# A macaron decoder layer on eight cores: channel mixer steps of single tiles laid between the token mixers' steps

## The diff under test

Of the first channel mixer, tiles 0, 1 and 2 stay joint. Tile 3 of the first channel mixer, and tiles 0 and 1 of the second, are now done alone, each as a run of steps `gx` (a gate and up column of one tile) and `dx` (a down column of one tile), and this run is woven with the steps of the token mixers. Tiles 2 and 3 of the second channel mixer stay joint, after the token mixers. A single tile has its own weight loads; `gx` computes SiLU on ACT as tanh and with one more DVE operation. Where before the token mixers were woven tile by tile, their steps are now long runs over all tiles (`low`, `gated`, `cross`, `att`, `merge`, `normed`). The wait that the planner weighs gets a pseudo-random addend from a table of seeds, one for each 40 turns. The sum of squares of a norm is now added up on DVE to one tile (7 additions) and summed over partitions by one matmul; before there were 4 additions and 4 matmuls. The weights of the token mixers' tile 0 are loaded from the f32 originals rather than from the converted copy, and the conversions are spread over more loads. Buffers were rearranged to hold this, and both channel mixers' down sums share `hS`.

```diff
-NS = 4
-CLOSING = (0, 3, 1, 2)
-OPENING = (2, 3, 0, 1)
+WIDE = ((0, 6), (6, 6), (12, 6), (18, 4))
+JOINT = {1: (0, 1, 2), 2: (2, 3)}
+CLOSING = (0, 1, 2)
...
 def norm_steps(w, t):
-    return [("sq", w, t, p) for p in range(4)] + [("on", w, t)] + [("nm", w, t, c) for c in range(8)]
+    return [("sq", w, t, c) for c in range(8)] + [("on", w, t)] + [("nm", w, t, c) for c in range(8)]
...
+def wide_steps(f, t):
+
+    o = []
+    for s, (base, ns) in enumerate(WIDE):
+        o += [("gx", f, j, t) for j in range(base, base + ns)]
+        o += [("dx", f, s, c, t) for c in range(8)]
+    return o
...
-def mixer_steps(pace, out, begun):
-
-    att = []
+def mixer_steps(pace):
+
+    low, gated, cross, att, merge, normed = [], [], [], [], [], []
     for t in range(NT):
...
+        low += proj_steps(t) + query_steps(t, range(8))
+        gated += gates_steps(t) + chunk_steps(t)
+        cross += cross_steps(t)
+        att += attention_steps(t)
+        merge += merge_steps(t) + out_steps(t)
+        normed += norm_steps("n", t)
+    fill = wide_steps(1, 3) + wide_steps(2, 0) + wide_steps(2, 1)
+    closed = norm_steps("u", 3) + norm_steps("z", 0) + norm_steps("z", 1)
+    g, d, n = closing_runs(1, "u", CLOSING)
+    first = [r[:m] for r, m in ((low, 28), (gated, 11), (cross, 8))]
+    _, n, _, own = pace.weave([g], [n], [d], first, until=2)
+    gone = set(pace.order)
+    low, gated, cross = ([x for x in r if x not in gone] for r in (low, gated, cross))
+    pace.weave([n + att], [low, gated, cross], [merge[:-2], normed[:-17]], [fill, closed])
+    pace.weave([merge[-2:], normed[-17:]], [[("gu", 2, j, 2) for j in range(4)]])
...
+    def transfer(self, b, n, moved):
+
+        if n < NRING:
+            return moved, 0.0
+        wide = from_f32(b)
+        end = max(self.freed.get(self.loads[n - NRING], NEVER) if n - NRING < len(self.loads) else NEVER, moved) + (3.1 if wide else 1.6)
+        return end, end + (2.8 if wide else 2.2)
...
     def rank(self, s, progress, main, i):
-        return max(self.begin(s) - self.free[0], SLACK), progress - (LEAD if main else 0.0) - (0.0 if cost(s) else LIGHT), i
+        seed = SEEDS[min(self.turn // SEGMENT, len(SEEDS) - 1)]
+        a, b = ((seed * (self.turn * 31 + i * 7 + k) * 2654435761 >> 7) % 1024 / 1024 for k in (1, 2))
+        wait = max(self.begin(s) - self.free[0], SLACK)
+        return wait + WAIT_SHARE * a, progress + PROGRESS_SHARE * b * (seed > 0) - (LEAD if main else 0.0) - (0.0 if cost(s) else LIGHT), i
...
+            elif k == "gx":
+                act.wait_ge(*after("g", s))
+                silu_free(s)
+                e.activation(out=silu_at(s), in_=ps(s, "g"), func=AF.Tanh, scale=0.5).then_inc(ACT, 1)
...
+            elif k == "gx":
+                f, j, t = s[1:]
+                dve.wait_ge(*after("tanh", s))
+                stt(silu_at(s), silu_at(s), 1.0, ps(s, "g"), ALU.add, ALU.mult).then_inc(DVE, 1)
+                dve.wait_ge(*after("u", s))
+                dve.wait_ge(*after("m", s))
+                tt(a_at(f, t, j - WIDE_OF[j]), silu_at(s), ps(s, "u"), ALU.mult).then_inc(DVE, 1)
...
             elif k == "on":
-                sums = norm_places(*s[1:])[1]
                 pe.wait_ge(*empty(s, "o"))
-                for p in range(4):
-                    pe.wait_ge(*after("s", ("sq", *s[1:], p)))
-                    i = e.matmul(ps(s, "o"), lhsT=ones[:], rhs=sums[p], start=p == 0, stop=p == 3)
-                i.then_inc(PE, 1)
+                pe.wait_ge(*after("s", ("sq", *s[1:], 7)))
+                e.matmul(ps(s, "o"), lhsT=ones[:], rhs=whole_sum(*s[1:]), start=True, stop=True).then_inc(PE, 1)
```

More of the change, by code:

```diff
@@ L60, in joint @@
         for j in range(base, base + ns):
-            for t in range(NT):
+            for t in JOINT[f]:
                 pace.put(("gu", f, j, t))
@@ L338, in begin @@
             t = max(t, self.ready.get(n, NEVER))
-        n = len(self.loads)
+        if s in DELAY:
+            n, after = DELAY[s]
+            t = max(t, self.ready.get(n, NEVER) + after)
+        n, moved = len(self.loads), self.moved
         for b in blocks(s):
             if b not in self.left:
-                if n >= NRING:
-                    t = max(t, self.freed.get(self.loads[n - NRING], NEVER) + 5.0)
+                moved, landing = self.transfer(b, n, moved)
+                t = max(t, landing)
                 n += 1
@@ L433, in ffn2_steps @@
+    gone = set(pace.order)
+    low, gated, cross = ([x for x in r if x not in gone] for r in (low, gated, cross))
+    pace.weave([n + att], [low, gated, cross], [merge[:-2], normed[:-17]], [fill, closed])
+    pace.weave([merge[-2:], normed[-17:]], [[("gu", 2, j, 2) for j in range(4)]])
+def ffn2_steps(pace):
+    pace.weave([[("gu", 2, j, 3) for j in range(4)]], [[x for t in JOINT[2] for x in down_steps(2, 0, t)]])
     joint(pace, 2, [])
-    g, d, n = closing_runs(2, "z", range(NT))
-    pace.weave([g], [n[:31]], [d[:24]])
+    g, d, n = closing_runs(2, "z", JOINT[2])
+    pace.weave([g], [n[:9]], [d[:8]])
@@ L664, in blocks, with from_f32 @@
     return []
+def from_f32(block):
+    return block[0] in ("gu", "dn", "xw", "gx", "dx") or block[1] == 0
 PLAN = plan()
@@ L777, in build_program @@
     P = sb("P", [128, 3, TT], F32)
-    Rr = [sb(f"R{i}", [128, TT], F32) for i in range(2)]
+    F = [sb(f"F{i}", [128, TT], F32) for i in range(2)]
     cs = sb("cs", [128, 2 * TT], F32)
     ga = sb("ga", [128, TT], BF16)
-    root0 = sb("root0", [128, TT], F32)
     wa2 = sb("wa2s", [128, 256], BF16)
@@ L811, in build_program @@
     spilled = [semaphore(f"spilled{t}") for t in range(NT)]
-    res_in = [semaphore(f"res_in{i}") for i in range(3)]
-    res_out = [semaphore(f"res_out{i}") for i in range(3)]
+    xs_in = [semaphore(f"xs_in{i}") for i in range(4)]
+    res_in = [semaphore(f"res_in{i}") for i in range(8)]
+    res_out = [semaphore(f"res_out{i}") for i in range(8)]
     krope_in = semaphore("krope_in")
@@ L931, in norm_places, with whole_sum @@
     def norm_places(w, t):
-        if w == "n" and t < 3:
-            ring_, sums, root = gT, accs, (root0[:], Rr[1][:], X[8][:])[t]
-        elif w == "n":
-            ring_, sums, root = (X[6][:], X[7][:]), (M[:, 0, :], M[:, 1, :]), X[4][:]
-        elif w == "u":
-            ring_, sums, root = [P[:, i, :] for i in range(3)], (Rr[0][:], Rr[1][:]), P[:, 2, :]
-        else:
-            ring_, sums, root = [X[i][:] for i in ((6, 7, 8) if w == "x" else (6, 7, 4, 5))], (Rr[0][:], Rr[1][:]), X[8][:]
-        return ring_, [half(sums[i // 2], i % 2) for i in range(4)], root
+        if w == "n":
+            return (X[0][:], X[1][:]), X[2][:], X[8][:]
+        if (w, t) in FILL_NORMS:
+            return (F[0][:], F[1][:]), aF[:, 4:6, :].rearrange("p a n -> p (a n)").bitcast(F32), F[0][:]
+        if w == "u":
+            return (P[:, 0, :], P[:, 1, :]), P[:, 2, :], P[:, 2, :]
+        return (X[6][:], X[7][:]), X[8][:], X[8][:]
+    def whole_sum(w, t):
+        return half(norm_places(w, t)[0][0], 0)
     def norm_from(w, t, c):
-        return h_at(1 if w in ("x", "u") else 2, t, c)
+        if (w, t) == ("x", 3):
+            return X[c % 4][:]
+        return res_at(t, c) if w == "n" else h_at(1 if w in ("x", "u") else 2, t, c)
     def norm_to(w, t, c):
@@ L986, in down_weights, with wide_weights @@
         return [w[:, (c // 2) % 2, j, (c % 2) * 128:(c % 2 + 1) * 128] for j in range(ns)]
+    def wide_weights(f, part, t, c):
+        base, ns = WIDE[part]
+        w = ring[PLACE["dx", f, part, t, c // 2] % NRING][:, 0:256 * ns].rearrange("p (j n) -> p j n", j=ns)
+        return [w[:, j, c % 2 * 128:(c % 2 + 1) * 128] for j in range(ns)]
     def tensor(pe, e):
@@ L1005, in tensor @@
                          stop=c == 7).then_inc(PE, 1)
-            elif k in ("gw", "gu"):
+            elif k in ("gw", "gu", "gx"):
                 f, j, t = (1, *s[1:]) if k == "gw" else s[1:]
-                block = ("gu", f, j)
+                block = blocks(s)[0]
                 w = weights(block, 2048, 16)
@@ L1030, in tensor @@
                                             *(() if f == 1 and t < 2 and base + j < 3 else (f,)), base + j, t)))
-                    i = e.matmul(ps(s, "y"), lhsT=w[j], rhs=a_at(t, j), start=j == 0, stop=j == ns - 1)
+                    i = e.matmul(ps(s, "y"), lhsT=w[j], rhs=a_at(f, t, j), start=j == 0, stop=j == ns - 1)
+                i.then_inc(PE, 1)
+            elif k == "dx":
+                f, part, c, t = s[1:]
+                base, ns = WIDE[part]
+                pe.wait_ge(*landed(blocks(s)[0]))
+                pe.wait_ge(*empty(s, "y"))
+                w = wide_weights(f, part, t, c)
+                for j in range(ns):
+                    pe.wait_ge(*after("a", ("gx", f, base + j, t)))
+                    i = e.matmul(ps(s, "y"), lhsT=w[j], rhs=a_at(f, t, j), start=j == 0, stop=j == ns - 1)
                 i.then_inc(PE, 1)
             elif k == "on":
```

(155 more changed lines are left out.)

471 lines of the change are left out of this document (232 added, 239 removed).

## The computation

```python
def _swiglu(x, wg, wu, wd):
    return (jax.nn.silu(x @ wg) * (x @ wu)) @ wd          # D_MODEL 1024, D_FF 2816

def _mixer(h, mem, positions, ...):
    u = _rmsnorm(h, mix_norm)
    z = u @ w_in
    cq, ckv, krope, gq, gk, gv, ga, gr, xq, gz = _split_cols(z, IN_WIDTHS)
    o_mla = _mla(cq, ckv, krope, positions, ...) @ mla_w_o      # causal attention, 8 heads
    o_gla = _gla(gq, gk, gv, ga, gr, ...) @ gla_w_o             # chunks of 64, a running state
    o_x = _cross(xq, _rmsnorm(mem, mem_norm), x_w_kv) @ x_w_o   # 256 memory tokens
    gates = jax.nn.sigmoid(gz.reshape(B, S, N_BRANCH, D) + gate_bias)
    merged = gates[:, :, 0] * o_mla + gates[:, :, 1] * o_gla + gates[:, :, 2] * o_x
    return merged @ w_out

h = h + 0.5 * _swiglu(_rmsnorm(h, ffn1_norm[l]), ffn1_wg[l], ffn1_wu[l], ffn1_wd[l])
h = h + _mixer(h, mem, positions, ...)
h = h + 0.5 * _swiglu(_rmsnorm(h, ffn2_norm[l]), ffn2_wg[l], ffn2_wu[l], ffn2_wd[l])
return _rmsnorm(h, final_norm)
```

## Where the time went without the edit

| | us |
|---|---|
| median of 3 runs | 1766.6 (1765.9 to 1767.34) |
| the profiled execution's own time | 1767.55 |
| its span on the slowest core (core 4) | 1766.5 |
| spans of the eight cores | 1751.5 to 1766.5 |

### One profiled run, no edit

How to read it: one execution, slowest core, us unless ns; L and a number is a source line. 1 busy time by engine, 2 the same in 40 slices (tenths; PEclk the granted TensorE clock), 3 DMA queues, 4 the chain that set the end, 5 groups by cost and what they waited for, 6 DMA issues and landing times.

```text
span 1766.5 us, 25488 instructions; the slowest of 8 cores (1751.5 to 1766.5 us)
## 1 busy us (share of the span) xinstructions
PE 1639.3 (93%) x7680; PEld 741.0 (42%) x7680; DVE 907.7 (51%) x1554; ACT 735.0 (42%) x1189; POOL 114.4 (6%) x205
## 2 busy tenths in 40 slices
PE   5999999999997778989999998989989999999996
PEld 2344444444443333434344443434444444444443
DVE  4754673425676544466455543334565253343567
ACT  4311112110465757876778777854220101101034
POOL 0021101000010000002000100010000000000000
PEclk9999999999998989999999999999999999999998
DMA  8459999941243132346233713246624222212113
GB/s 208 99 68 118 131 125 130 120 80 37 108 151 127 49 117 75 105 128 210 92 102 128 222 50 106 91 168 215 149 96 67 48 48 37 42 26 48 25 49 143
DMA packets 57795, 182.63 MB, mean 103 GB/s; under 512 B 7040, under 2 KB 11392, under 8 KB 57216
## 3 DMA queue, kind: packets, MB, share of 16 engines
q0 software_dynamic: 24992, 83.83, 27.6%
q1 hardware_dynamic: 32672, 97.18, 16.7%
HBM read 210.28 MB, written 41.68 MB: 143 GB/s over the span
## 4 chain that ended last, share of the span: by engine, by line
PE 82%; issue 5%; ACT 5%; DMA 4%; DVE 3%; ACTq 0%; DVEq 0%; POOL 0%; SPq 0%; POOLq 0%
PE ps_all L1020 33%; PE ps_all L993 23%; PE ps_all L1031 16%; PE ps_all L1122 3%; PE ps_all L1109 3%; PE ps_all L1130 1%; DMA hS<-spill 1%; ACT P L1383 1%; DMA B<-X 1%; PE ps_all L1038 1%; DVE B L1487 1%; ACT hS L1463 1%; ACT L1247 1%; ACT X L1247 0%; DVE X L1484 0%
## 5 line engine op out<-in xcount | busy, mean ns | idle before, releaser
L1020 PE MATMUL ps_all<-B,ring 128*128 128x512 bf16 x1664 | 370.1, 381 | 5.7 <-DVE B L1487 5.6
L1280 ACT ACTIVATE X<-ps_all 128x512 f32<-128x512 f32 x166 | 99.0, 596 | 637.9 <-PE ps_all L1020 629.1
L993 PE MATMUL ps_all<-nt,ring 128*128 128x512 bf16 x1344 | 322.2, 387 | 5.7 <-DVE hS L1487 2.8
L1484 DVE TENSOR_TENSOR oa<-X,ps_all 128x512 bf16<-128x512 f32 x166 | 114.0, 688 | 387.3 <-PE ps_all L1020 360.9
L1031 PE MATMUL ps_all<-oa,ring 128*128 128x512 bf16 x1376 | 302.3, 379 | 5.4 <-DVE oa L1484 3.0
L1020 PEld LDWEIGHTS ps_all<-B,ring 128*128 128x128 bf16 x1664 | 163.1, 98 | 204.7 <-issue 13.3
L1020 PE MATMUL ps_all<-nt,ring 128*128 128x512 bf16 x1056 | 233.0, 379 | 2.9 <-DVE nt L1487 2.9
L1031 PEld LDWEIGHTS ps_all<-oa,ring 128*128 128x128 bf16 x1376 | 134.1, 98 | 169.0 <-issue 8.5
L993 PEld LDWEIGHTS ps_all<-nt,ring 128*128 128x128 bf16 x1344 | 131.8, 99 | 165.3 <-issue 21.2
L1383 ACT ACTIVATE P<-ps_all 128x512 bf16<-128x512 f32 (+1 forms) x288 | 149.8, 574 | 59.7 <-PE ps_all L1109 48.4
L1487 DVE SCALAR_TENSOR_TENSOR hS<-ps_all,hS 128x512 f32<-128x512 f32 x216 | 143.1, 689 | 42.6 <-DMA hS<-spill 17.6
(11 more groups left out here) (213 smaller groups left out, 1398.5 us busy)
## 6 DMA issues: line engine op xcount, KB each, us to landing
ring<-wb SPq DMA_DIRECT2D x112, 512.0 KB, 4.5
wb<-wm POOLq DMA_DIRECT2D x28, 512.0 KB, 50.3
ring<-wb SPq DMA_DIRECT2D x48, 256.0 KB, 3.7
ring<-f1g POOLq DMA_DIRECT2D x22, 512.0 KB, 19.8
ring<-f2g POOLq DMA_DIRECT2D x22, 512.0 KB, 5.3
hS<-spill POOLq DMA_DIRECT2D x24, 256.0 KB, 4.2
spill<-hS POOLq DMA_DIRECT2D x24, 256.0 KB, 3.1
hS<-x SPq DMA_DIRECT2D x8, 512.0 KB, 9.6
```

The costliest lines, as they stand in the source:

```text
L993: i = e.matmul(out, lhsT=w[:, k, col:col + 128], rhs=source(k), start=k == 0, stop=k == nk - 1)
L1020: i = e.matmul(ps(s, name), lhsT=w[:, o + c, :], rhs=source, start=c == 0, stop=c == 7)
L1280: e.activation(out=silu_at(s), in_=ps(s, "g"), func=AF.Silu).then_inc(ACT, 1)
L1484: return e.tensor_tensor(out=out, in0=a, in1=b, op=op)
```

## A guess before measuring

PE was taken to bound the kernel, idle only in the token mixers. 1766.6 - 50 (idle) - 15 (clock) - 8 (norms) gave about 1694, plus 4 for late loads: 1698 us, range 1660 to 1742.

## On the chip

Run time went down by 1.3%.

| | us |
|---|---|
| before, median (lowest to highest) | 1766.25 (1765.11 to 1767.34) |
| after, median (lowest to highest) | 1741.51 (1739.10 to 1749.53) |
| after / before, 95% interval | 0.9871 (0.9843 to 0.9900) |
| the profiled execution of after, slowest core | 1739.1, span 1737.8 |

The kernel became faster by 25 us, or 1.3% (by the interval 18 to 28 us), where 68 us were forecast. On the chip the changed kernel varies more than the one before, by 10 us over its four runs where the one before spreads over 2. In some runs of these kernels part of the cores is granted a lower clock and takes longer, and the ratios leave out the runs that this clearly lengthens.

The account below looks back on a forecast made before the run.

Parts of the forecast that it names:

- The filling and its size: Token mixers: single-tile channel mixer work fills PE's gaps; 50 of the 82 us of idle time go, 30 stay.
- ACT and DVE were said not to bind: Token mixer stretch, about 1,100 us: ACT rises from 547 to about 590 us, DVE from 422 to about 630.
- The step that failed: Token mixer stretch: weights loaded three times more raise the DMA share from 0.4 to about 0.6, room enough if loads come in time.
- late loads: Allowance of 4 us added to about 1694 us for weight loads that come late.
- 15 us for the clock: Token mixer stretch: 15 of the 23 us lost to a lowered granted clock come back.
- 8 us for 39 matmuls: Norms: 13 norms x 3 matmuls x 0.215 us saved, 8 us.
- Its cost of 23 us: Token mixers, 480 to 1300 us: a mean granted clock of 0.972 costs 820 x 0.028, about 23 us.
- The way to the other side: Single-tile runs: late weight blocks on one in-order queue stall PE about 3 us at 40 loads, 1790 us; slower 0.11.

## Looking back

### Why the prediction had the direction right and the size wrong

**Main cause.** Single-tile channel mixer work fills PE's gaps in the token mixers. There PE's idle time fell from 82.2 to 40.9 us. With the same work laid in one piece instead, a core whose clock was not lowered took 1861 us beside 1738, 123 us more (and 95 more than the kernel before); 42 of the 123 are waits at norms, which had less work beside them in that order. The prediction said this and the direction was right. Its size was not: 68 us forecast, 25 measured, and the 1741.5 us lie at the very edge of its range of 1660 to 1742.

**The filling and its size.** It expected 50 us of idle time to go there; 41 went. ACT and DVE were said not to bind, with about 590 and 630 us in a stretch of about 1,100, and they did not: from 400 to 1500 us they were busy 598 and 618. The planner's searched order has a part in it: with all seeds at zero the kernel took 1753.2 us, 12 us more.

**The step that failed** was "their share in the stretch rises from 0.4 to about 0.6. That is room enough", with 4 us allowed for late loads. The mean was right, 0.64 over 400 to 1500 us. But it was taken over the token mixers, and the sum let the first channel mixer stay as it was. There the transfers already crowded in the kernel before, whose conversions of the token mixers' weights from f32 to bf16, DRAM to DRAM, were issued at 109 to 319 us. PE was idle 6.8 us in the whole stage and waited for no load in it:

```profile
200.00:400.00 200.00, 200.00 (x964) 94.18 (x963) 100.17 (x164) 34.54 (x60) 21.22 (x38) 1.00 0.89 115
```

The change had put something new beside them: tile 3 of x, in SBUF from the start before, is now streamed in chunks through four slots. In the windows of 10 us from 110 to 150 us the DMA share was about 1.0; one chunk took 41.1 us, PE stood 27.9 us for a norm, and the first channel mixer's idle time rose from 6.8 to 37.0 us. With that tile loaded early and whole the kernel took 1714.9 us, 26.6 us less. This is the largest part of the 43 us that were missing from the forecast; 9 are idle time in the token mixers that did not go, and 8 are busy time. The chunk loads are in the change's code, but not in the lines of its diff shown ahead of the prediction, and the prediction did not ask what the rearranged buffers meant for x.

**What made the chunk late** is the 42 weight conversions. Without them the chunks were not late, PE was full from 100 to 200 us, and the kernel took 1726.5 us; loading the tile early brought nothing on top (1730.6 us). Holding the conversions back 12 loads took the wait away too, but made 54 us of waits for weights after the start out of 9, over half of them at 400 to 500 us where the single tile begins: 1761.6 us. So in this kernel the conversions cost more than they gave, 15 us, as long as x was streamed beside them. With x loaded early they gained 16 us (1714.9 beside 1730.6 us): without them the later tiles' loads read twice as much and go by GpSimd's queue, and PE was idle 16 us more from 700 to 1500 us. What they must not stand beside is a load with a short lead. That issuing on another queue does not separate them is what the Trainium skill says, "DMA: Bandwidth & Descriptors", section "Issuing engines are not separate DMA queues": all issuers' transfers run on the same 16 engines and interleave. The trace agrees: the chunks go by SyncE's queue, the conversions by GpSimd's, and the chunks' median fell from 15.2 to 5.1 us when only the conversions moved.

**The clock and the norms.** The prediction counted 15 us for the clock and 8 us for 39 matmuls; PE's busy time fell by 15.3 us in all, of which 39 x 0.215 are 8.4 us, so that 7 are left for the clock. Its cost of 23 us was read from a mean granted clock over stretches that hold idle time, where a low clock costs nothing, and the new stall brought a dip of its own. That this is why 8 us are missing is argued and no run shows it.

**The way to the other side** was late weight blocks, 3 us at each of 40 loads (120 us, which on its 1694 would be 1814 us and not the 1790 it gave). That did not come: the largest wait for a weight block is 5.4 us, and all of them, the start included, are 12 us; even with a single-tile run in one piece PE was full at a DMA share of 0.97 to 1.03.

**The sum.** By the two profiled spans: 41 us from the token mixers, 15 from busy time, 3 at the end, less 30 in the first channel mixer: 29 us. The medians differ by 25 us, as the changed kernel's runs spread over 10 us. What stays open is the 11 us of idle time at 400 to 500 us (14 us without the conversions), where the first token mixer weights, the spills and the single tile's loads start together; no run took these apart.

### What to carry to other kernels

Filling an engine's gaps with independent work paid even though that work needs its weights loaded again, here with a ring of seven slots; no run tried fewer. Look for the loads with the shortest lead that the same change brings in: a mean DMA share says nothing of them, and one late chunk held a fixed order for 28 us. Before moving bulk transfers out of the way, look at what they will stand beside next; loading tile 3 of x early gained 27 us, holding the conversions back lost 20.

### What the runs showed of the hardware

A 256 KB load on one queue, which took 5.1 us in the median and 7.3 at most with the conversions held back, took 15.2 us in the median and up to 41.1 us while conversions from another queue ran. In the windows of 10 us around the stall, on core 6 of the changed kernel, the granted clock fell to 0.50, the 1.2 GHz level, after PE had stopped in the window before, stood at 0.70 in the window in which PE started again, and was full in the next:

```profile
130.00:140.00 10.00, 3.55 (x17) 1.40 (x15) 0.00 (x0) 0.00 (x0) 1.73 (x3) 0.94 1.02 140
140.00:150.00 10.00, 0.00 (x0) 0.00 (x0) 1.13 (x2) 1.74 (x3) 0.00 (x0) 0.50 1.02 163
150.00:160.00 10.00, 0.00 (x0) 0.00 (x0) 1.55 (x3) 0.78 (x2) 0.00 (x0) 0.50 0.90 195
160.00:170.00 10.00, 8.52 (x30) 3.44 (x31) 6.55 (x10) 3.56 (x5) 0.00 (x0) 0.70 0.44 146
170.00:180.00 10.00, 10.00 (x48) 4.55 (x47) 10.00 (x17) 0.00 (x0) 1.25 (x2) 1.00 0.00 0
```

In the window where it came back PE did 30 matmuls in 8.52 us, where at the full clock 10 us hold 48, so that these 30 would take 6.2 us: about 2.3 us lost beside the 28 idle ones.
